# The last layer and its expert choice, run for half of the tokens at a time

## The diff under test

The last layer's linears, attention, recurrence, norms and queries run twice, for tokens 0 to 255 and then for 256 to 511; the recurrent state and the running maximum are kept between. All 83 weight tiles of the layer are loaded and split in both passes; two weight tiles' products of 256 columns share a PSUM bank. The choices of blocks 0 and 1 run in the background of the first queries and of the second pass, and each tick of the second pass, once the choice of block 0 is there, fetches two of the first half's 256 down row sets, through 5 slots, later 7. What is left of them comes first in the tail, then up rows of block 0 alone (the choices of blocks 2 and 3 in the background), down rows of block 2 alternating with up rows of block 1, those of 3 with 2, and up rows of block 3 alone, through 15 slots.

```diff
-GATHER_SLOTS = 15
-EARLY_SLOTS = 7
+W = T // 2
+HB = TB // 2
+EARLY_SLOTS = 3
+LAG = 4
+ROWS_A_TICK = 2
...
-    plan += tiles_of("at_q", "w_in_2", 0, D) + tiles_of("at_k", "w_in_2", D, P) + tiles_of("at_v", "w_in_2", D + P, P)
-    plan += tiles_of("ml_qk", "w_in_2", 1280, D) + tiles_of("ml_v", "w_in_2", 2304, D)
-    plan += tiles_of("mo", "w_in_2", 3344, D) + tiles_of("ml_gates", "w_in_2", 3328, 16)
-    plan += tiles_of("ga", "w_in_2", 4368, D) + tiles_of("mix_att", "w_branch_attn", 0, D, True)
-    plan += tiles_of("gm", "w_in_2", 5392, D) + tiles_of("mix_ml", "w_branch_mlstm", 0, D)
-    return plan + tiles_of("out_2", "w_out_2", 0, D) + tiles_of("pq", "w_query", 0, D)
+    for r in range(2):
+        plan += tiles_of(("at_q", r), "w_in_2", 0, D) + tiles_of(("at_k", r), "w_in_2", D, P)
+        plan += tiles_of(("at_v", r), "w_in_2", D + P, P) + tiles_of(("ml_qk", r), "w_in_2", 1280, D)
+        plan += tiles_of(("ml_v", r), "w_in_2", 2304, D) + tiles_of(("mo", r), "w_in_2", 3344, D)
+        plan += tiles_of(("ml_gates", r), "w_in_2", 3328, 16) + tiles_of(("ga", r), "w_in_2", 4368, D)
+        plan += tiles_of(("mix_att", r), "w_branch_attn", 0, D, True) + tiles_of(("gm", r), "w_in_2", 5392, D)
+        plan += tiles_of(("mix_ml", r), "w_branch_mlstm", 0, D) + tiles_of(("out_2", r), "w_out_2", 0, D)
+        plan += tiles_of(("pq", r), "w_query", 0, D)
+    return plan
 
...
+    def half_linear(n, x, r, after, lo=6, hi=8):
+
+        for i in range(0, n // P, 2):
+            bank = o.bank(lo, hi)
+            both = min(2, n // P - i)
+            for c in range(both):
+                m = weights()
+                at = 0
+                for k in range(pace[0], KT, pace[0]):
+                    o.add("half_linear", m, at, k, x, r, c, i + c == 0, bank, landed[m])
+                    o.tick()
+                    at = k
+                o.add("half_linear", m, at, KT, x, r, c, i + c == 0, bank, landed[m])
+                if tiles[m][3]:
+                    busy[landed[m][0]] = False
+                if c + 1 < both:
+                    o.tick()
+            after(i // 2, bank)
+            o.tick()
+
+    def until(*names):
+        while not all(name in seen for name in names):
...
+    def layer3(r):
+        half_linear(D, "h3", r, rotated(("at_q", r)))
+        half_linear(P, "h3", r, rotated(("at_k", r)))
+        half_linear(P, "h3", r, token_major(("at_v", r)))
+        until(("rotated", ("at_k", r), 0), ("turn", ("at_v", r), 0))
+        o.background(windowed(r))
+        half_linear(D, "h3", r, lambda i, bank: o.add("ml_copy", r, i, bank))
+        half_linear(D, "h3", r, token_major(("ml_v", r)))
+        half_linear(D, "h3", r, sigmoid_of(("mo", r)))
+        until(("windowed", r), ("sigmoid", ("mo", r), 3))
+        o.add("settle", ("mlstm", r))
+        gate_banks = o.that_bank(4), o.that_bank(5)
+        o.add("ml_gates", r, weights(), *gate_banks)
+        o.add("ml_rows", r, *gate_banks, o.bank(4, 6), o.bank(4, 6))
+        o.add("settle", ("mlstm2", r))
+        if r:
+            until(("chosen", HB - 1))
+        o.background(*(in_turn(mlstm, (n, n + 2), r, n) for n in range(2)))
+        half_linear(D, "h3", r, sigmoid_of(("ga", r)))
+        half_linear(D, ("att", r), r, lambda i, bank: o.add("mix_att", r, i, bank))
+        half_linear(D, "h3", r, sigmoid_of(("gm", r)))
+        until(("mlstm", 2, r), ("mlstm", 3, r), ("sigmoid", ("gm", r), 3))
+        o.add("ml_split", r)
+        half_linear(D, ("hm", r), r, lambda i, bank: o.add("mix_ml", r, i, bank))
+        bank = o.that_bank(4)
+
+        def add_branch(i, b):
+            o.add("add_branch", r, i, b)
+            squares(3 + r, i, bank)
+
+        o.add("mix_split", r)
+        half_linear(D, ("mix", r), r, add_branch)
+        squares_done(3 + r, KT // 2 - 1)
+        o.add("norm_4", r, bank)
+
+
 
...
+
+    def queries(r):
+        def copied(i, bank):
+            o.add("pq_copy", r, i, bank)
+            seen.add(("pq", r, i))
+
+        half_linear(D, ("h4", r), r, copied)
+
+    ring, held, waiting, fetched = [0, 1, 4, 5, 8], {}, [], [0]
     sums = {}
-    for n in range(len(units) + 1):
-        if n < len(units) and units[n][1] == 1 and units[n][0] + 1 < TB:
-            chooser = choose(units[n][0] + 1)
-        for k in range(TOPK):
-            if n < len(units):
-                j, h = units[n]
-                o.add("down", j, TOPK * h + k, fetched)
-                fetched += 1
-                if k % 2:
-                    next(chooser, None)
-            if n:
-                j, h = units[n - 1]
-                if j not in sums:
-                    sums[j] = o.that_bank(2 * (j % 2)), o.that_bank(2 * (j % 2) + 1)
-                o.add("up", j, TOPK * h + k, fetched, sums[j])
-                fetched += 1
-        if n < len(units):
-            o.add("expert_weights", *units[n])
-        if n and units[n - 1][1] == H - 1:
-            o.add("finish", units[n - 1][0], sums[units[n - 1][0]])
+
+    def use(kind, j, m, n, slot):
+        if kind == "down":
+            o.add("down", j, m, n, slot)
+            if m == P - 1:
+                seen.add(("downs", j))
+                if j >= HB:
+                    o.add("expert_weights", j)
+        else:
+            if m == 0:
+                sums[j] = o.that_bank(2 * (j % 2)), o.that_bank(2 * (j % 2) + 1)
+            o.add("up", j, m, n, slot, sums[j])
+            if m == P - 1:
+                o.add("finish", j, sums[j])
+
+    def row(kind, j, m, lag):
+        n = fetched[0]
+        slot = min(ring, key=lambda s: held.get(s, -1))
+        o.add("fetch", kind, j, m, n, slot, held.get(slot))
+        held[slot] = n
+        fetched[0] += 1
+        waiting.append((kind, j, m, n, slot))
+        while len(waiting) > lag:
+            use(*waiting.pop(0))
+
+    def early_rows():
+        o.add("early_slots")
+        for j in range(HB):
+            while ("index", j) not in seen or ("token_rows", 0) not in seen:
+                yield
+            if j == 1:
+                ring.extend([9, 10])
+            for m in range(P):
+                row("down", j, m, LAG)
+                if m % ROWS_A_TICK == ROWS_A_TICK - 1:
+                    yield
+
+    o.add("rope_tables")
+    o.add("sinks")
+    o.add("keys_load")
+    squares_done(2)
+    o.add("norm_3", squares2)
+    pace[0] = KT
+    layer3(0)
+    o.background(in_turn(choose, range(HB)), token_rows(0))
+    queries(0)
+    rows_a = early_rows()
+    o.background(rows_a)
+    layer3(1)
+    o.background(in_turn(choose, range(HB, TB)), token_rows(1))
+    queries(1)
+    while o.running.count(rows_a):
+        o.running.remove(rows_a)
+    o.add("settle", "tail")
+    o.add("tail_slots")
+    ring += [2, 3, 6, 7, 11, 12, 13, 14]
+    weighed = [j for j in range(HB) if ("downs", j) in seen]
+    for j in weighed:
+        o.add("expert_weights", j)
+    for _ in rows_a:
+        pass
+    while waiting:
+        use(*waiting.pop(0))
+    for j in range(HB):
+        if j not in weighed:
+            o.add("expert_weights", j)
+    for m in range(P):
+        row("up", 0, m, 0)
+        if m % 2:
+            o.tick()
+    for j in range(HB, TB):
+        until(("index", j), ("token_rows", 1))
+        for m in range(P):
+            row("down", j, m, 0)
+            row("up", j - 1, m, 0)
+            if m % 2:
+                o.tick()
+    for m in range(P):
+        row("up", TB - 1, m, 0)
     return o.items
...
-        late_rows = sb("late_rows", [P, GATHER_SLOTS - EARLY_SLOTS, D])
-        p_h, p_q = (sb(n, [P, KT, T]) for n in ("p_h", "p_q"))
-        p_rows = sb("p_rows", [P, TB, D])
-        p_scr, p_misc = (sb(n, [P, KT * T]) for n in ("p_scr", "p_misc"))
-        early_rows = sb("early_rows", [P, EARLY_SLOTS, D])
...
+            def half_linear(m, first, end, x, r, c, opens, bank, raw_at):
+                if first == 0:
+                    e.wait_ge(*at["weights", m])
+                    if c == 0:
+                        own(bank)
+                o = banks[bank[0]][:, W * c:W * c + W]
+                for k in range(first, end):
+                    if opens:
+                        e.wait_ge(*at["x", x, k])
                     if tiles[m][3]:
                         t = mm(o, raw[:, raw_at[0], k], a_out[:, k], k == 0, k == KT - 1)
                     else:
-                        t = products(o, m % SPLIT, slice(0, P), k)
+                        t = products(o, m % SPLIT, slice(0, P), k, r)
                 if end == KT:
                     names = [("raw_free", *raw_at)] if tiles[m][3] else []
...
-            def down(j, m, n):
-                row = row_slot(slot_of(n))
+            def down(j, m, n, slot):
+                row = row_slot(slot)
                 e.wait_ge(*at["row", n])
                 if m == 0:
                     e.wait_ge(*at["rows_of", j])
                 e.tensor_tensor_reduce(row, row, by_token(j), 1.0, 0.0, ALU.mult, ALU.add,
```

(198 more changed lines are left out.)

682 lines of the change are left out of this document (355 added, 327 removed).

## The computation

```python
h = rmsnorm(x, norm1_gain)
aq, ak, av, mq, mk, mv, mi, mf, mo, gate_a, gate_m = split_columns(h @ w_in)
att = sliding_window_attention(rope(rmsnorm(aq)), rope(rmsnorm(ak)), av, sinks)   # window 128
hm = mlstm_chunkwise(mq, mk, mv, i_pre, f_pre)            # state carried over chunks of tokens
hm = rmsnorm(hm) * sigmoid(mo)
mixed = sigmoid(gate_a) * (att @ w_branch_attn) + sigmoid(gate_m) * (hm @ w_branch_mlstm)
x = x + mixed @ w_out
xb = rmsnorm(x, norm2_gain)                               # then, for each block of 128 tokens:
q = (xb @ w_query).reshape(t, 8, 2, 64)
top_s, top_i = top_k(einsum('thpd,hpkd->thpk', q, sub_keys), 16)
best_s, idx = top_k of the 16 x 16 sums of the two sides, 16 # 8 heads x 16 = 128 experts a token
gate = softmax(best_s)
act = gelu(einsum('td,thkd->thk', xb, expert_down[idx]))  # a row of 1,024 for every token and choice
x = x + einsum('thk,thkd->td', gate * act, expert_up[idx])
```

## Baseline

| | before |
|---|---|
| median of 3 runs | 3514.89 us (3510.98 to 3526.82) |
| profiled execution, its span | 3515.93 us, 3514.1 us |
| granted TensorE clock, mean | 0.933 of full |
| busy: TensorE, VectorE, ScalarE, GpSimd | 2719.1, 1621.8, 1001.3, 1632.1 us |
| gathers (the software queue) | 536.94 MB of 664.59 MB |
| last layer begins (its rope table) | 1232.5 us |
| first gather issued | 2076.2 us |

### Its profile

How to read it: one execution, slowest core, us unless ns; L and a number is a source line. 1 busy time by engine, 2 the same in 40 slices (tenths; PEclk the granted TensorE clock), 3 DMA queues, 4 the chain that set the end, 5 groups by cost and what they waited for, 6 DMA issues and landing times.

```text
span 3514.1 us, 28393 instructions
## 1 busy us (share of the span) xinstructions
PE 2719.1 (77%) x10044; PEld 1612.9 (46%) x10044; DVE 1621.8 (46%) x3036; ACT 1001.3 (28%) x1829; POOL 1632.1 (46%) x1288
## 2 busy tenths in 40 slices
PE   3788888887886879969999737767767777777778
PEld 2576676565665557745557522222222222222223
DVE  4566644212222243333222386664666466644442
ACT  3444333333454244433223311111111111111111
POOL 1353322232222223301013237777778777777775
PEclk7899999798998989988999869999999999999999
DMA  4332203221010112201022239999999999999998
GB/s 170 108 96 84 84 7 96 60 72 42 25 31 18 51 48 67 67 25 31 20 71 84 60 131 358 368 346 409 385 356 343 408 385 372 355 384 397 409 409 334
DMA packets 330715, 664.59 MB, mean 189 GB/s; under 512 B 22224, under 2 KB 189264, under 8 KB 330448
## 3 DMA queue, kind: packets, MB, share of 16 engines
q0 software_dynamic: 147456, 536.94, 39.8%
q1 hardware_dynamic: 183120, 125.84, 11.9%
HBM read 660.60 MB, written 2.10 MB: 189 GB/s over the span
## 4 chain that ended last, share of the span: by engine, by line
POOL 17%; PE 16%; DMA 12%; issue 6%; DVE 3%; ACT 1%; ACTq 0%; DVEq 0%; POOLq 0%
PE bank L848 15%; POOL late_rows L2349 9%; POOL early_rows L2349 8%; DMA early_rows<-in_up,p_misc 5%; DMA late_rows<-in_up,p_misc 4%; DMA late_rows<-in_down,p_misc 2%; DVE p_scr L1698 1%; DMA early_rows<-in_down,p_misc 1%; DVE late_rows L2265 1%; DVE p_misc L2234 0%; DMA raw<-in_w_in 0%; ACT m_ga L1245 0%; DVE early_rows L2265 0%; PE bank L852 0%; ACT aux L1245 0%
## 5 line engine op out<-in xcount | busy, mean ns | idle before, releaser
L2305 POOL TENSOR_TENSOR w_low<-raw,w_high 128x1024 fp32r<-128x1024 f32 (+1 forms) x156 | 384.9, 2468 | 1210.5 <-ACT w_high L1245 1210.3
L848 PE MATMUL bank<-late_rows,p_misc 128*128 128x512 f32 x1088 | 542.0, 625 | 194.2 <-DMA late_rows<-in_up,p_misc 160.6
L848 PE MATMUL bank<-early_rows,p_misc 128*128 128x512 f32 x960 | 480.4, 625 | 224.8 <-DMA early_rows<-in_up,p_misc 205.0
L848 PE MATMUL bank<-x_high,w_high 128*128 128x512 f32 (+1 forms) x1264 | 563.9, 446 | 113.2 <-DVE x_low L1698 32.4
L848 PE MATMUL bank<-x_low,w_high 128*128 128x512 f32 (+1 forms) x1264 | 520.1, 411 | 0.0
L848 PE MATMUL bank<-x_high,w_low 128*128 128x512 f32 (+1 forms) x1264 | 519.0, 411 | 0.0
L2265 DVE CUSTOM_DVE_ANT_0 late_rows<-late_rows,p_rows 128x1024 f32<-128x1024 f32 x272 | 332.5, 1225 | 312.7 <-DMA late_rows<-in_down,p_misc 312.3
L848 PEld LDWEIGHTS bank<-late_rows,p_misc 128*128 128x128 f32 x1088 | 189.2, 192 | 534.4 <-DMA late_rows<-in_up,p_misc 375.4
L848 PEld LDWEIGHTS bank<-early_rows,p_misc 128*128 128x128 f32 x960 | 166.2, 192 | 531.4 <-DMA early_rows<-in_up,p_misc 338.1
L2265 DVE CUSTOM_DVE_ANT_0 early_rows<-early_rows,p_rows 128x1024 f32<-128x1024 f32 x240 | 293.1, 1224 | 249.3 <-DMA early_rows<-in_down,p_misc 249.0
L1245 ACT ACTIVATE p_misc<-const,p_misc 128x128 f32<-128x128 f32 x512 | 191.7, 399 | 707.3 <-PE bank L848 666.8
(11 more groups left out here) (311 smaller groups left out, 3100.5 us busy)
## 6 DMA issues: line engine op xcount, KB each, us to landing
raw<-in_w_in SPq DMA_DIRECT2D x50, 512.0 KB, 3.6
raw<-in_w_ada_T SPq DMA_DIRECT2D x48, 512.0 KB, 4.6
raw<-in_w_in_a SPq DMA_DIRECT2D x32, 512.0 KB, 4.6
raw<-in_w_kv SPq DMA_DIRECT2D x16, 512.0 KB, 3.8
raw<-in_w_in_b SPq DMA_DIRECT2D x16, 512.0 KB, 3.8
late_rows<-in_down,p_misc POOLq DMA_INDIRECT x272, 6.4
late_rows<-in_up,p_misc POOLq DMA_INDIRECT x272, 6.5
raw<-in_w_out_a SPq DMA_DIRECT2D x8, 512.0 KB, 4.0
```

Source lines behind the costliest of these rows:

```text
L848: return e.matmul(o, l, r, start=start, stop=stop)
L2305: e.tensor_tensor(low, raw[:, slot, :, 0:n], high.bitcast(F32), ALU.subtract).then_inc(*pool.done(("weights", m), ("raw_free", slot, use)))
```

## Timing with the edit

Run time went up by 3.9%.

| | before | after |
|---|---|---|
| median | 3520.86 us (3510.98 to 3528.96, 4 runs) | 3656.56 us (3648.8 to 3658.04, 4 runs) |
| ratio | | 1.0386, 95% interval 1.036 to 1.0413 |
| span of the profiled execution | 3514.1 us | 3653.5 us |

The change made the kernel 3.9% slower; 3450 us was forecast, in a range of 3350 to 3570. Of the layer's 83 weight tiles 75 are split in each pass; the eight of the attention branch are multiplied as they were loaded. The first is the windows of the trace of before, cut at the end of the last layer's last norm (1992) and at the first gather (2076). Its columns are the stretch, its length, each engine's busy us with its instructions, the granted clock of TensorE as a share of full, the share of the transfer engines, and GB/s.

A forecast was written before the change was run, and what follows sets the result against it. Gather pairs were to pace the tail overall, TensorE its up rows alone, and VectorE's in-order work the second pass. The layer at 940 us (96 more) and the tail at 1,270 (168 less) net about -70: 3450 us, range 3350 to 3570.

The forecast's parts named there:

- let the layer grow by 96: Last layer: both passes together 940 us, 96 more than the 844 before.
- The tail: Row gathers after the layer: a pair of gathers sets the pace; sum 1,270 us, 168 less than before.
- The up rows alone: First and last block of the tail: TensorE, not the gathers, sets about 1.85 us each, twice 237 us.
- the mixed rows: Two mixed blocks of the tail: 256 x 2.65 = 680 us.
- The later choices: Tail: the later two choices hide under the up rows.
- The halving: Layer in two passes: 24 matmuls per tile and half take about 3 us; first pass about 410 us.
- A weight tile: Each pass of the layer: a weight tile's load, round and split hardly cycle faster than 3.9 us.
- The step that failed most: Second pass: VectorE near 500 us busy, in order, so the pass takes about 530 us.
- as priced beforehand: VectorE in the second pass: 168 x 1.3 us of dots and two choices of some 68 us.
- strongest slower way: Second pass: VectorE's and GpSimd's queues block each other, 650 us, total 3565 us; all slower outcomes 0.19.

## Afterwards

### Why the prediction was wrong

The main cause: running the layer in two halves and putting the choices and the early fetches into the second half lengthened the layer by 294 us, and the gathers got only 155 us shorter. The forecast let the layer grow by 96. The table is the account of the traces. The kernel before took 760 us to the layer's last norm, 84 to the first gather and 1,438 for the gathers; "the second pass" is the stretch from the end of the first queries to the second pass's last norm.

| part | us | how it is known |
|---|---|---|
| two bare halves, 426 + 429, for 760 | +95 | the first pass; the second with choices and rows taken out |
| two choices in the second pass | +72 | 501 with them and 429 without |
| early down rows in the second pass | +134 | 635 with them and 501 without |
| queries and the joint to the gathers, 28 + 49 for 84 | -7 | the traces |
| tail, 1,283 for 1,438 | -155 | the traces |
| sum | +139 | spans 3653.5 and 3514.1 |

**The tail was right.** The forecast took 168 us from it and got 155. The up rows alone took 241 us for 128 (1.85 each was forecast, 241 / 128 = 1.88 measured), in the last block with TensorE busy for 233 of them; the mixed rows took 672 us with the transfer engines busy throughout (a share of 1.01 at 398 GB/s). The later choices hide under the up rows, as forecast: the block with them and the block without took 241 us both. So the sum didn't fail on what the change was to bring.

**The halving was mis-sized.** The forecast put the first pass at 410 us; with its queries it took 454. A weight tile was to take 3.9 us, which makes 324 us for 83 tiles; what the other 86 were, the forecast didn't say. TensorE's matmuls weren't the reason: they start every 0.12 us with 256 columns for 0.233 with 512. What doesn't halve is its idle time at the places where the layer's steps wait for each other: for the rounding of the next input TensorE waited 30.9 us in the whole layer before and 40.5 in the first pass alone, for ScalarE's results 46 and 36. Before, TensorE was idle for 760 - 665 = 95 us of the layer; the first pass alone has 426 - 334 = 92 and the bare second one (without choices and early rows) 429 - 354 = 75. That is +72 of idle time, and its busy time grew by another 23, at a lower granted clock (0.90 and 0.87 for 0.92).

**The step that failed most is from VectorE's busy time to the length of the second pass.** The forecast summed VectorE's work to near 500 us and gave the pass about 530, as if VectorE would hardly wait. The busy time was right, with the second queries 475 + 42 = 516 us. The length was 635 + 49 = 684: these 154 us and the 44 of the first pass are the 198 by which the layer was longer than forecast. VectorE's queue is in order and holds steps of the layer that TensorE waits for, so a dot or a choice in front of them delays TensorE, and later VectorE waits in turn for the layer. The extra work is then not filled into the gaps; much of it adds to the pass. Without the early rows the kernel took 3729.2 us and the pass 501, without the choices too the pass took 429: each load had its own price, 134 and 72 us, for 168 x 1.3 = 218 and about 136 us of VectorE's time as priced beforehand. By the traces VectorE was busy 219 and 129 us longer with them.

**The early rows block two queues at once.** TensorE's busy time in the second pass is 28 us longer with the rows than without (409 for 381, with as many matmuls), and its idle time 106. By what the profile shows to have ended them, 42 of these 106 us end with a split of GpSimd, 32 with VectorE and 32 with ScalarE, which itself waits for VectorE more than without the rows (96.9 us for 54.1 at the attention's softmax). The lines of TensorE's waits for the split (engine and line waiting, what ended it, us, times, longest us), in the second pass of the changed kernel and then without early rows:

```profile
PE bank L1007 <- POOL w_low L2552: 48.7, 17, 7.8
```

```profile
PE bank L1006 <- POOL w_low L2551: 6.9, 4, 2.4
```

The split is late because it stands behind a fetch in GpSimd's queue, and the fetch waits for a slot that a dot must free, as GpSimd's waits in the changed kernel show (here and in the next two lines with the second queries):

```profile
POOL late_rows L2601 <- DVE p_misc L2513: 81.7, 22, 9.8
...
PEld bank L1007 <- POOL w_low L2552: 68.6, 23, 9.3
...
PE bank L1007 <- POOL w_low L2552: 53.3, 20, 7.8
```

The dot itself is slowed while a split runs, 1,540 ns on the mean for 1,225 before. With dots over 64 columns instead of 1,024 the kernel took 3561.7 us, with splits of 16 columns instead of 128 it took 3588.26, with both 3515.08, in one run each; the second pass fell by 69, 68 and 109 us. No single queue sets it. With short splits the mean dot is 1,252 ns again. With short dots the fetches into the same slots still waited 70.3 us for them, so it is the dot's turn in VectorE's queue that they wait for, more than its length. The short splits also shorten the layer's own splits, so that the 109 us aren't the rows' price alone.

The forecast named this as its strongest slower way, two queues that block each other and a pass of 650 us, and gave all slower outcomes together 0.19. It is what happened to the early rows; the time of 3565 us that it named for this way fell short by 91, for the first pass took 44 us more than forecast, the second 34 more than the 650 and the tail 13 more. The 72 us of the choices and the 95 of the halving stand outside of it. Fetching a sixteenth of the bytes beside short dots took another 17 us off the pass, so the shared transfer engines are not the main part. The Trainium skill, in "GPSIMD Engine Reference", section "1. Specifications", says that GpSimd shares its SBUF interfaces with VectorE and contends with VectorE instructions that have two SBUF inputs; the trace agrees, with 2.21 us for an addition of two SBUF tiles while a split ran and 0.69 for a multiplication with an input in PSUM.

**The clock went with the gaps.** The granted clock of TensorE was 0.92 in the layer before, 0.78 in the second pass, 0.84 there without early rows and 0.87 without choices too. In the kernel with the choices ahead of the pass, TensorE was idle for 32 us and its matmuls of 256 columns then started every 0.21 us, later every 0.12, as its timeline shows.

```profile
1811.93 2.05 PE L1007 MATMUL bank<-pads,const 128*128 128x512 f32 x2 [32.03 <-ACT pads L1455]
...
1816.12 0.41 PE L1007 MATMUL bank<-x_high,w_low 128*128 128x256 f32 x1
1816.33 0.41 PE L1007 MATMUL bank<-x_high,w_high 128*128 128x256 f32 x1
...
1818.08 0.28 PE L1007 MATMUL bank<-x_high,w_high 128*128 128x256 f32 x1
1818.20 0.28 PE L1007 MATMUL bank<-x_low,w_high 128*128 128x256 f32 x1
```

So part of the prices above is TensorE running slower after a wait: 2,424 matmuls of the second pass are busy for 409 us, and 2,421 for 381 without the early rows. These 28 us of the rows' 134 go with the lower granted clock (0.78 for 0.84); the other 106 are idle time. No run sets the clock apart from the waits.

**What the early rows are worth.** They are a gain within the change (3656.56 with them, 3729.2 without), for they make the tail 229 us shorter and the second pass 134 and its queries 19 longer. They don't pay for the halving and the choices that they need, 95 + 72 us.

### What to carry to other kernels

Before splitting a stage in two to overlap it with the next, price the split by itself: the matmuls may halve exactly, but the idle time at the stage's joints comes twice (here 92 and 75 us of TensorE idle for 95). Background work isn't free because its engine has idle time left: if it stands in an in-order queue that the stage needs, take a good part of its time as an addition (here 134 us for 219 of VectorE, and 72 for 129), and look for waits that run through two queues: here a matmul waited for a weight split, the split for a fetch, the fetch for a slot, and the slot for a dot in VectorE's queue. One run with the background work taken out, and one with the halving alone, gives the price of each part.

### What was not expected of the hardware

The dot over two SBUF inputs that met a GpSimd subtraction of 128x1024 hardly advanced until that ended: it took 3.80 us instead of 1.22, with a split of 2.40 us inside it. Issuing a gather was slower beside long dots in the second pass, 1,395 ns on the mean beside dots of 1,024 columns and 983 beside dots of 64. It isn't the dots alone: in the tail of the kernel without early rows, gathers beside dots of 1,024 columns took 1,031 ns on the mean, and what makes the difference stays open. And the weight loads, one for each matmul, stayed hidden at 256 columns, 0.12 us from start to start.
